# Modulation in four quarters, with the K and Q projections of the first head group run together

## The diff under test

A modulation group now holds 512 shift columns and the 512 scale columns of the same input columns, so that one group completes a quarter (four blocks) of the input. All of x is loaded ahead of them. K and Q are projected together, one weight piece of K and one of Q in turn, K in banks 0 to 3 and Q in banks 4 to 7. Bank 7 also takes the column sums of the modulation: Q's last token tile is therefore closed after each quarter, three partial tiles are copied out, and VectorE adds them at the end. The forget matmuls, the norms of K and Q and their transposes come in the V chunk. There 15 later modulation pieces are summed (16 before, over K's end, Q and V); the sixteenth is in the second head group, whose first weight piece is followed by the turning of the finished columns.

```diff
 N_OUT = D // COLS
 
 ADA = 1024
-ADA0_GROUPS = 2 * D // ADA
+ADA0_COLS = 512
+ADA0_GROUPS = D // ADA0_COLS
+ADA0_K = ADA0_COLS // P
 ADA0_RING = 4
+SUM_COLS = 2 * ADA0_K
 ADA_GROUPS = 2
 ADA_BODY = ADA_GROUPS * KT
 UNITS = HG * TT
...
         o_back2 = at("o_back2", [P, 2, S], F32, B0 + 73728)
         ret_out = at("ret_out", [P, HG, S], F32, B0 + 53248)
 
-        ada0_raw = at("ada0_raw", [P, ADA0_RING, 2 * ADA], F32, B0)
+        q_parts = at("q_parts", [P, ADA0_GROUPS - 1, COLS], F32, B0 + 40960)
+        ada0_raw = at("ada0_raw", [P, ADA0_RING, 2, 2, ADA0_COLS], F32, B0)
         ada0_acc = at("ada0_acc", [P, 2, ADA], F32, B0 + 32768)
         square_out = at("square_out", [P, D], F32, B0 + 49152)
...
 
         def first_chunk(g):
 
-            return WC if g == 0 else 0
+            return 2 * WC if g == 0 else 0
 
         pieces, group_at = {}, {}
         next_piece = 0
-        for stage, (c0, c1, count) in enumerate(((WC, 18, KT), (0, 18, 2 * KT), (0, 30, 40), (0, 28, 40))):
+        for stage, (c0, c1, count) in enumerate(((16, 21, 15), (0, 18, 33), (0, 30, 40), (0, 28, 40))):
             base = next_piece
             for c in range(c0, c1 + 1):
                 end = base + count * (c - c0 + 1) // (c1 - c0 + 1)
...
             if t < TT - 1:
                 eng.wait_ge(z_done, (TT - 1) * z + t + 1)
             else:
-                eng.wait_ge(w_used, WRING + WC * (z + 1))
+                eng.wait_ge(w_used, WRING + (2 * WC - 1 if isinstance(z, int) and z == 0 else WC * (z + 1)))
 
         def head_out(k):
 
...
                     sp.dma_start(ada_raw[:, j % 2, :],
                                  w_ada[:, j % KT, 2 * D + ADA * (j // KT):2 * D + ADA * (j // KT + 1)]).then_inc(ada_in[j % 2], 16)
 
+            def load_first(c):
+
+                hold(sp, w_split, c + 1)
+                k = 2 * (c // 2)
+                sp.dma_start(w_raw[:, c % WRING, :].rearrange("p (k n) -> p k n", k=2),
+                             w_in[:, k:k + 2, FOX_COL[c % 2]:FOX_COL[c % 2] + COLS]).then_inc(w_in_sem[c % WRING], 16)
+
+            for t in range(TT):
+                sp.dma_start(x_st[:, t, :], x_rows[t]).then_inc(x_in[t], 16)
+            first_after = {(0, 4): (0, 1), (0, 6): (2, 3), (1, 1): (4,), (1, 2): (5,), (1, 5): (6,), (1, 6): (7,)}
+            for g in (2, 3):
+                first_after.update({(g, 0): (4 * g,), (g, 2): (4 * g + 1,), (g, 5): (4 * g + 2,), (g, 7): (4 * g + 3,)})
             for g in range(ADA0_GROUPS):
-                m, a = g // 2, g % 2
                 for n in range(KT // 2):
 
                     hold(sp, ada0_used, KT * g + 2 * n + 2)
-                    sp.dma_start(ada0_raw[:, n % ADA0_RING, :].rearrange("p (k n) -> p k n", k=2),
-                                 w_ada[:, 2 * n:2 * n + 2, D * a + ADA * m:D * a + ADA * (m + 1)]).then_inc(ada0_in[n % ADA0_RING], 16)
-                    if g == 0 and n < TT:
-                        sp.dma_start(x_st[:, n, :], x_rows[n]).then_inc(x_in[n], 16)
-                    if 8 * a + n in (6, 8, 10, 12):
-                        load_w(w_in, FOX_COL[0], 4 * m + (8 * a + n - 6) // 2, 0)
+                    for a in range(2):
+                        sp.dma_start(ada0_raw[:, n % ADA0_RING, :, a, :],
+                                     w_ada0[:, 2 * n:2 * n + 2, a, ADA0_COLS * g:ADA0_COLS * (g + 1)]).then_inc(ada0_in[n % ADA0_RING], 16)
+                    for c in first_after.get((g, n), ()):
+                        load_first(c)
 
...
                     act.activation(act32[:, 4 * q:4 * q + 4, P * t:P * (t + 1)],
                                    psum[:, q, :].rearrange("p (k s) -> p k s", k=4), ACT.Copy).then_inc(xt_out, 1)
 
-            def modulate(m):
-
-                act.wait_ge(mod0_ready, m + 1)
-                act.wait_ge(xt_out, 4 + 4 * TT)
-                for k in range(8 * m, 8 * m + 8):
-                    act.activation(act32[:, k, :], act32[:, k, :], ACT.Identity, scale=mod_cols[:, 16 + k:17 + k],
-                                   bias=mod_cols[:, k:k + 1]).then_inc(h_scaled, 1)
-                    act.wait_ge(h_scaled, k + 1)
-                    act.activation(act_hi[:, k, :], act32[:, k, :], ACT.Copy).then_inc(act_rounded, 1)
+            def modulate(k):
+
+                if k % ADA0_K == 0:
+                    act.wait_ge(mod0_ready, k // ADA0_K + 1)
+                act.activation(act32[:, k, :], act32[:, k, :], ACT.Identity, scale=mod_cols[:, 16 + k:17 + k],
+                               bias=mod_cols[:, k:k + 1]).then_inc(h_scaled, 1)
+                act.wait_ge(h_scaled, k + 1)
+                act.activation(act_hi[:, k, :], act32[:, k, :], ACT.Copy).then_inc(act_rounded, 1)
 
             def round_w(c, w0, r0):
...
                 take_xt(t)
             act.wait_ge(f_in, 16)
             act.activation(f_hi[:, :, :], f_raw[:, :, :], ACT.Copy).then_inc(f_rounded, 1)
-            for m in range(2):
-                for c in range(4 * m, 4 * m + 4):
-                    round_w(c, 0, 0)
-                modulate(m)
+            act.wait_ge(xt_out, 4 + 4 * TT)
+            round_w(0, 0, 0)
+            round_w(1, 0, 0)
+            for g in range(ADA0_GROUPS):
+                modulate(4 * g)
+                modulate(4 * g + 1)
+                if g == 0:
+                    round_w(2, 0, 0)
+                round_w(4 * g + 3, 0, 0)
+                modulate(4 * g + 2)
+                modulate(4 * g + 3)
+                if g < ADA0_GROUPS - 1:
+                    for c in range(4 * g + 4, 4 * g + 7):
+                        round_w(c, 0, 0)
+
+                    act.wait_ge(w_used, WRING + 4 * g + 4)
+                    act.activation(q_parts[:, g, :], psum[:, 7, :], ACT.Copy).then_inc(q_part_out, 1)
 
             def forget_log():
 
...
                 z0 = FOX_CHUNKS * g
                 for c in range(first_chunk(g), FOX_W):
                     round_w(c, FOX_W * g, FOX_W // WRING * g)
-                    if g == 0 and c == 11:
-                        forget_log()
-                    if g == 0 and c == 13:
-                        forget_round()
-                    if g > 0:
+                    if g == 0:
+                        if c == 17:
+                            take_z(zst, z0)
+                            take_z(v_sb, z0 + 1, TT - 1, TT)
+                        if c == 19:
+                            for h in range(HG):
+                                take_heads(kT, h, h, head_cols[:, 1:2])
+                        if c == 20:
+                            forget_log()
+                            for h in range(HG):
+                                if h == 2:
+                                    forget_round()
+                                take_heads(qT, HG + h, h, head_cols[:, 0:1])
+                    else:
                         fox_tail(g - 1, c)
-                    if c == 9:
-                        take_z(zst, z0)
-                    if 13 <= c <= 16:
-                        take_heads(kT, 8 * g + c - 13, c - 13, head_cols[:, 1:2])
...
 
             def mod0(m):
 
-                dve.wait_ge(ada0_sum, 2 + 2 * m + 2)
-                sh, sc = slice(8 * m, 8 * m + 8), slice(16 + 8 * m, 24 + 8 * m)
-                dve.tensor_tensor(mod_cols[:, sh], psum[:, 5 + m, 0:8], vec_cols[:, sh], ALU.add)
-                chain(dve.tensor_tensor(mod_cols[:, sc], psum[:, 5 + m, 8:16], vec_cols[:, sc], ALU.add))
-                dve.scalar_tensor_tensor(mod_cols[:, sc], mod_cols[:, sc], 1.0, vec_cols[:, 96 + 8 * m:104 + 8 * m],
+                dve.wait_ge(ada0_sum, 2 + m + 1)
+                sh, sc = slice(ADA0_K * m, ADA0_K * (m + 1)), slice(KT + ADA0_K * m, KT + ADA0_K * (m + 1))
+                sums = psum[:, 7, 0:SUM_COLS]
+                dve.tensor_tensor(mod_cols[:, sh], sums[:, 0:ADA0_K], vec_cols[:, sh], ALU.add)
+                chain(dve.tensor_tensor(mod_cols[:, sc], sums[:, ADA0_K:SUM_COLS], vec_cols[:, sc], ALU.add))
+                dve.scalar_tensor_tensor(mod_cols[:, sc], mod_cols[:, sc], 1.0, vec_cols[:, 96 + ADA0_K * m:96 + ADA0_K * (m + 1)],
                                          ALU.add, ALU.mult).then_inc(mod0_ready, 1)
...
 
+            def between(g, k):
+
+                if g == 0:
+                    if k == 7:
+                        take_vectors()
+                    if k in (10, 14):
+                        split_w((k - 10) // 4, 0)
+                    if k == 12:
+                        dve.wait_ge(f_rounded, 1)
+                        dve.tensor_tensor(f_lo[:, :, :], f_raw[:, :, :], f_hi[:, :, :].bitcast(F32), ALU.subtract).then_inc(f_split, 1)
+                    return
+                h0 = ADA0_K * (g - 1)
+                if k == 1:
+                    mod0(g - 1)
+                if k in (2, 3):
+                    split_h(h0 + k - 2)
+                if k in (5, 6):
+                    split_h(h0 + k - 3)
+                if k in (9, 12):
+                    split_w(4 * g + (k - 9) // 3, 0)
```

(198 more changed lines are left out.)

## What the kernel has to compute

```python
def reference(x, c, w_ada, b_ada, norm1_w, w_in, forget_bias, q_norm_w, k_norm_w, ...):
    c_act = jax.nn.silu(c)
    mod = c_act @ w_ada[l] + b_ada[l]                       # w_ada: 2048 x 12288
    sh1, sc1, g1, sh2, sc2, g2 = jnp.split(mod[:, None, :], 6, axis=-1)
    h = rms_norm(x, norm1_w[l]) * (1.0 + sc1) + sh1
    z = h @ w_in[l]                                         # w_in: 2048 x 7176
    qa, ka, va, fa, qb, kb, vb, gb = jnp.split(z, splits, axis=-1)
    qa = rms_norm(qa.reshape(B, S, H, d), q_norm_w[l]).transpose(0, 2, 1, 3)
    ka = rms_norm(ka.reshape(B, S, H, d), k_norm_w[l]).transpose(0, 2, 1, 3)
    log_f = jax.nn.log_sigmoid(fa + forget_bias[l])
    o_a = forgetting_attention(qa, ka, va, log_f)           # causal softmax with summed log_f
    qb, kb = rotate(qb), rotate(kb)
    o_b = rms_norm(retention(qb, kb, vb), ret_norm_w[l]) * jax.nn.silu(gb)
    x = x + g1 * (jnp.concatenate([o_a, o_b], axis=-1) @ w_out[l])
    h2 = rms_norm(x, norm2_w[l]) * (1.0 + sc2) + sh2
    return x + g2 * hierarchical_moe(h2, ...)               # top-1 group, top-2 experts
```

## Where the time went without the edit

| what | before |
|---|---|
| median of three runs | 2191.22 us |
| the profiled execution's own time | 2194.76 us |
| its span | 2192.8 us |
| TensorE matmul busy | 1973.3 us (90%) |
| VectorE busy | 1210.9 us (55%) |
| mean granted TensorE clock | 0.966 |
| one split of a weight piece on VectorE (L1065) | 1222 ns |
| the same piece's rounding on ScalarE (L782) | 1058 ns |
| one summed modulation piece (L1128) | 1282 ns |
| one projection matmul (L1510) | 394 ns, overlapping the next |

### Profiler output for the unedited kernel

How to read it: one execution, slowest core, us unless ns; L and a number is a source line. 1 busy time by engine, 2 the same in 40 slices (tenths; PEclk the granted TensorE clock), 3 DMA queues, 4 the chain that set the end, 5 groups by cost and what they waited for, 6 DMA issues and landing times.

```text
span 2192.8 us, 25579 instructions
## 1 busy us (share of the span) xinstructions
PE 1973.3 (90%) x9063; PEld 1174.2 (54%) x9063; DVE 1210.9 (55%) x1313; ACT 472.3 (22%) x704; POOL 107.4 (5%) x164
## 2 busy tenths in 40 slices
PE   2679999999999989999769999989899999999997
PEld 2457787788788868778643333333333333333332
DVE  5947456545665755433544555545545554554555
ACT  5242422232224222522201111111111111111111
POOL 2001000000000000200000000000000000000000
PEclk8789999999999999999879999999999999999997
DMA  9936275345656654724439999999999999999995
GB/s 373 379 117 208 70 260 191 98 163 197 204 173 210 222 173 173 240 93 148 179 115 416 408 412 408 408 400 399 410 404 400 406 414 401 395 410 403 399 412 222
DMA packets 133756, 630.97 MB, mean 288 GB/s; under 512 B 14112, under 2 KB 14216, under 8 KB 80064
## 3 DMA queue, kind: packets, MB, share of 16 engines
q1 hardware_dynamic: 126640, 602.98, 71.8%
q0 software_dynamic: 7056, 27.18, 3.8%
HBM read 628.49 MB, written 11.57 MB: 292 GB/s over the span
## 4 chain that ended last, share of the span: by engine, by line
PE 51%; DMA 35%; DVE 9%; issue 2%; ACT 1%; POOL 1%; SPq 1%; DVEq 0%; POOLq 0%; ACTq 0%
DMA m_raw<-in_w 32%; PE psum L1509 10%; PE psum L1511 10%; PE psum L1510 10%; PE psum L1799 9%; PE psum L1788 3%; DMA ada_raw<-in_w_ada 3%; DVE ada_acc L1082 2%; PE psum L1827 2%; PE psum L1560 1%; PE psum L1586 1%; PE psum L1684 1%; PE psum L1696 1%; DVE h L1340 1%; DVE ada_acc L1128 1%
## 5 line engine op out<-in xcount | busy, mean ns | idle before, releaser
L1799 PE MATMUL psum<-m_raw,xT 128*64 128x512 f32 x1056 | 513.9, 606 | 70.2 <-DMA m_raw<-in_w 60.0
L1800 PE MATMUL psum<-m_raw,xT 128*64 128x512 f32 x1056 | 516.3, 608 | 0.0
L1509 PE MATMUL psum<-w_hi,act_hi 128*128 128x512 f32 x1152 | 466.5, 405 | 25.1 <-DVE act_lo L1060 7.8
L1511 PE MATMUL psum<-w_hi,act_lo 128*128 128x512 f32 x1152 | 453.9, 394 | 0.0
L1510 PE MATMUL psum<-w_lo,act_hi 128*128 128x512 f32 x1152 | 453.6, 394 | 0.0
L1441 DVE TENSOR_TENSOR x<-x,psum 128x1024 f32<-128x1024 f32 x264 | 322.0, 1221 | 205.0 <-PE psum L1788 204.9
L1799 PEld LDWEIGHTS psum<-m_raw,xT 128*64 128x64 f32 x1056 | 122.1, 136 | 324.4 <-issue 322.2
L1065 DVE TENSOR_TENSOR w_lo<-w_raw,w_hi 128x1024 fp32r<-128x1024 f32 x144 | 175.8, 1222 | 185.3 <-ACT w_hi L782 183.6
L1509 PEld LDWEIGHTS psum<-w_hi,act_hi 128*128 128x128 f32 x1152 | 219.3, 190 | 77.9 <-DVE w_lo L1065 9.4
L1511 PEld LDWEIGHTS psum<-w_hi,act_lo 128*128 128x128 f32 x1152 | 219.2, 190 | 47.9
L1510 PEld LDWEIGHTS psum<-w_lo,act_hi 128*128 128x128 f32 x1152 | 219.5, 190 | 43.6
(11 more groups left out here) (264 smaller groups left out, 1472.7 us busy)
## 6 DMA issues: line engine op xcount, KB each, us to landing
m_raw<-in_w SPq DMA_DIRECT2D x396, 1024.0 KB, 23.5
ada_raw<-in_w_ada SPq DMA_DIRECT2D x128, 512.0 KB, 4.3
w_raw<-in_w_in SPq DMA_DIRECT2D x112, 512.0 KB, 4.6
ada_raw<-in_w_ada SPq DMA_DIRECT2D x32, 1024.0 KB, 9.9
w_raw<-in_w_out SPq DMA_DIRECT2D x32, 512.0 KB, 3.8
x_st<-in_x SPq DMA_DIRECT2D x4, 1024.0 KB, 15.8
x<-in_x POOLq DMA_DIRECT2D x4, 1024.0 KB, 14.2
h_dram<-h POOLq DMA_DIRECT2D x4, 1024.0 KB, 7.9
```

The costliest lines, as they stand in the source:

```text
L1509: mm(psum[:, t, :], act_hi[:, k, tok], wh, start=k == 0, stop=False)
L1511: m = mm(psum[:, t, :], act_lo[:, k, tok], wh, start=False, stop=k == KT - 1)
L1799: mu = mm(psum[0:SLOTS, 4, :], xT[:, k, :], m_raw[c][:, cols], start=k == 0, stop=k == KT - 1)
L1800: mv = mm(psum[SLOTS:P, 4, :], xT[:, k, :], m_raw[c + 1][:, cols], start=k == 0, stop=k == KT - 1)
```

## Timing with the edit

The edit hardly moved the run time (-0.49%).

The changed kernel takes 2181.64 us (median of five, 2180.29 to 2182.34), the kernel before in the same comparison 2192.51 us (2190.71 to 2193.64). The ratio is 0.9951 with a 95% interval of 0.9936 to 0.9965: 10.9 us less. The profiled execution took 2181.06 us with a span of 2179.4 us, 13.4 us under the span before.

A forecast was written before the change was run, and what follows sets the result against it. Bound first by the modulation stream, then by matmuls where the change acts: a 43 us gain, less 19 for the later stream end, leaves 24, less about 4 of new waits. Predicted 2171 us, range 2161 to 2184.

The forecast's parts named there:

- Main cause: Modulation stream: twelve of sixteen K and Q pieces move into its time, leaving 43.5 us in place of 86.5.
- V's start after: Behind the last modulation piece, put at 140 us: 30 us of sums, scaling, splitting, matmuls and low clock before V.
- The stream's end: Last modulation piece at 140 us, 19 us later, from added weight pieces, 2 KB rows and VectorE waiting some 5 us.
- Work moved behind V's start: In V's chunk: 10.9 us of forget matmuls and 2.6 us of K transposes move behind V's start.
- new waits in V's chunk: Crowded V chunk: K and Q normalized one behind the other, forget gate last; new waits of about 4 us.
- The sum: Whole kernel: gain of 43 us, 24 left after the later stream end, less about 4 of waits; 2171 us predicted.

## Review

### Why the prediction was right in direction and too large in size

- **Main cause, right.** The kernel became 10.9 us faster (2181.6 us against 2192.5) because TensorE multiplies Q's blocks, and three quarters of K's, while w_ada streams in: V began 34.3 us earlier, and 20.7 us of that were lost again inside V's chunk and its attention. With the same four quarters but K alone beside the stream and Q after it, the kernel took 2207.5 us, and V began at 196.4 us in place of 170.4. The whole gain and more hangs on Q.
- **V's start after, right; before, miscounted.** Forecast were 170 us after the change and 207.4 before. The trace has 170.4 and 204.7: Q's first transpose follows five blocks of V, not four. This took 2.7 us from the gain.
- **The stream's end, right in size, its reason only in part.** The last modulation piece was put at 140 us, on account of slower loads of 2 KB rows and some 5 us that VectorE would wait for TensorE, and it ended at 139.2. But from 20 to 120 us the loads ran at 363 GB/s, not 345 (388 before), and at 377 with the same rows in the variant told below, so at most 3% are the rows' own. The Trainium skill (DMA: Bandwidth & Descriptors, Specifications) gives 512 B as the smallest transfer for line rate; the 2 KB rows lie above that, and the trace agrees within these 3%. VectorE waited 10.3 us for column sums that stand behind the quarter's matmuls, twice the forecast, and 3.0 us for loads. Each quarter's end is a chain of 5.4 us on TensorE's path (copy out of the shared bank, sums, scaling, rounding, split). With the first quarter's weight splits moved behind its last piece, so that VectorE does not stand 5.9 us for ScalarE's rounding, V began 3.9 us earlier and the kernel took 2176.1 us; a stream bound by its loads alone would not have let that through.
- **Work moved behind V's start, right in size.** 10.9 us of forget matmuls and 2.6 us of K's transposes were charged in full. The rows show 11.1 us (four groups of 2.78 us) and 1.8 us (twice eight transposes, 0.9 us each), 12.9 in place of 13.5. What it left out is that VectorE's work stands right behind TensorE's: with 36 of the 48 forget matmuls left out the kernel took 2179.8 us and reached the first attention product no earlier (277.9 us against 276.6). TensorE then waited for Q's norm and for the softmax instead. TensorE is busy 100.1 us of the 106.2 from V's first matmul to that product and VectorE only 67.4, yet VectorE's order holds it.
- **The step that failed: new waits in V's chunk, 4 us forecast.** They measured 34.3 - 12.9 - 13.6 = 7.8 us, where 13.6 us is what was left of the gain at the first attention product. Two stops make most of it: the modulation pieces that stand, each waiting for its load, between the scores (216.3 us) and the first row maximum (221.8), and the forget gate behind Q's norm, after which TensorE waited 2.2 and 1.3 us and ran ten matmuls at the low clock, about 2 us more. With the pieces moved out of V the product came at 271.7 us, 4.9 us earlier; with the gate moved forward too, at 268.9, 7.7 us earlier, and 9.4 us earlier counted from V's start. The gate moved forward alone gained nothing there (278.2 us). Neither variant without the pieces in V is a faster kernel (2208.5 and 2206.7 us), since the second group pays for the 15 pieces.
- **The sum.** Forecast were 37.4 us at V's start, less 13.5 and 4: 20 us. Less 2.7 us of miscounting, 0.4 us by which V starts later than forecast and 3.8 us of waits, and 0.6 us more for the moved work, it is the 13.6 us seen at the first attention product. The profiled spans keep 13.4 us and the medians 10.9: the profiled executions lie 2.3 us above and 0.6 us below the medians of their kernels, so the last 2.5 us of the miss show at no landmark.

What stays open is how much a separate bank for the column sums would give: all eight are taken, and it was not tried. VectorE waited only 1.3, 2.8 and 4.5 us for the sums of the last three quarters, so its own work would soon be the limit.

### What to carry to other kernels

When an activation must wait for a long weight stream, feed every matmul that needs only a part of it, of several outputs at once, into the stream; here the finer groups without Q's matmuls lost 15.6 us, with the small work already moved behind the stream. Then read the next chunk on the engine that normalizes, as all the small work pushed behind the stream meets there: a stop of one engine is worth its length only if no second one stands behind it, so remove both before judging either (here nothing for one, 4.9 us for the other, 7.7 us for both). And look at each wait that an in-order engine makes for something that is not needed yet, as in the first quarter here, where moving two splits by a few pieces started all that follows 4 us earlier.

### What was not expected of the hardware

- After a wait of only 2.2 us TensorE's eight transposes took 1.60 us in place of 1.03, and after 1.3 us more of waiting ten matmuls of 512 columns ran 0.43 us apart, then 0.23 us apart, the lower and the higher level (1.2 and 2.4 GHz). The granted clock was 0.70 from 210 to 220 us. With the forget gate's first part moved ahead of the weight split only one wait of 1.0 us was left there, and the matmuls behind it ran 0.23 us apart. The Trainium skill (TensorE: Matmul & The Clock Gate, "Wait — 56ns, not 53.3ns?") gives 426.7 and 215.7 ns for the same width; the trace agrees at the low level and is 5% longer at the high one. Each quarter's start pays this too: the first ten matmuls of the last one, from 146.3 us on, are 0.43 us apart.
- The later modulation pieces have two buffers, and their loads land 4.6 us after issue (median). A buffer is thus taken for 4.6 + 1.28 = 5.9 us, and with two of them a piece can come every 2.9 us, an estimate. With all 48 pieces in the second group one came every 3.3 us (from 252.6 to 411.3 us), VectorE waited 41.7 us for their loads in 29 places, and TensorE 28.0 us for the weight splits behind them. Neither bandwidth (at most 265 GB/s in any 20 us from 300 to 400 us) nor VectorE's work (at most 15.0 us of those 20) was used up. So the rate of such pieces looks bound in the main by buffers and landing time. What makes the rest of the 3.3 us is open, and a third buffer was not tried.
